# Block products one pair earlier in each gated block, with the token sums moved to GpSimd

**Profiler page.** The page is one execution under the profiler, slowest core; times in us unless marked ns, Lnnn a source line. Parts: engine busy times, 40 slices in busy tenths (PEclk is TensorE's granted clock), DMA queues, the critical chain, the costliest instruction groups (busy, mean ns, idle before and its releaser), DMA issues.

```text
span 2675.4 us, 37108 instructions
## 1 busy us (share of the span) xinstructions
PE 2651.2 (99%) x14953; PEld 2317.0 (87%) x14953; DVE 1762.9 (66%) x2177; ACT 1081.5 (40%) x1497; POOL 71.2 (3%) x119
## 2 busy tenths in 40 slices
PE   8999999999999999999999999999999999999999
PEld 7888988888888888888878999988899988888998
DVE  7677563586666765667567776867676654676775
ACT  5555532332223422224465434445353432453433
POOL 1000000000000000000400000000000000000000
PEclk9999999999999999999999999999999999999999
DMA  4111232565565365654213233323233222232332
GB/s 144 63 63 63 75 99 94 183 202 199 200 208 191 132 209 196 217 189 143 79 48 95 95 95 111 99 91 95 95 111 109 97 94 95 79 111 87 119 95 79
DMA packets 257929, 324.33 MB, mean 121 GB/s; under 512 B 5766, under 2 KB 248708, under 8 KB 249604
## 3 DMA queue, kind: packets, MB, share of 16 engines
q1 hardware_dynamic: 245904, 245.12, 28.5%
q0 software_dynamic: 9216, 75.50, 7.7%
q10 hardware_dynamic: 2676, 1.84, 0.3%
HBM read 320.34 MB, written 2.10 MB: 121 GB/s over the span
## 4 chain that ended last, share of the span: by engine, by line
PE 92%; DVE 5%; ACT 2%; issue 1%; DMA 1%; ACTq 0%; DVEq 0%; SPq 0%
PE po L749 17%; PE po L751 17%; PE po L750 17%; PE po L1121 5%; PE po L1122 5%; PE po L1123 5%; PE po L919 2%; PE pm L949 2%; PE po L921 2%; PE po L920 1%; PE po L818 1%; PE pm L1123 1%; PE pm L1122 1%; PE pm L1121 1%; PE po L820 1%
## 5 line engine op out<-in xcount | busy, mean ns | idle before, releaser
L2264 DVE TENSOR_TENSOR w_lo<-w_raw,w_hi 128x1024 fp32r<-128x1024 f32 x364 | 432.9, 1221 | 186.6 <-ACT w_hi L1504 181.1
L1504 ACT ACTIVATE w_hi<-w_raw 128x1024 fp32r<-128x1024 f32 x326 | 329.2, 1050 | 541.4 <-PE po L751 529.6
L749 PE MATMUL po<-b_hi,w_hi 128*128 128x512 f32 x1008 | 392.8, 390 | 0.0
L750 PE MATMUL po<-b_lo,w_hi 128*128 128x512 f32 x1008 | 392.2, 389 | 0.0
L751 PE MATMUL po<-b_hi,w_lo 128*128 128x512 f32 x1008 | 392.2, 389 | 0.0
L749 PE MATMUL po<-a_hi,w_hi 128*128 128x512 f32 x976 | 380.4, 390 | 1.9 <-DVE w_lo L2264 1.9
L751 PE MATMUL po<-a_hi,w_lo 128*128 128x512 f32 x976 | 379.7, 389 | 0.0
L750 PE MATMUL po<-a_lo,w_hi 128*128 128x512 f32 x976 | 379.7, 389 | 0.0
L751 PEld LDWEIGHTS po<-b_hi,w_lo 128*128 128x128 f32 x1008 | 189.2, 188 | 39.6
L750 PEld LDWEIGHTS po<-b_lo,w_hi 128*128 128x128 f32 x1008 | 189.3, 188 | 38.8
L749 PEld LDWEIGHTS po<-b_hi,w_hi 128*128 128x128 f32 x1008 | 189.3, 188 | 38.7
(11 more groups left out here) (473 smaller groups left out, 5725.5 us busy)
## 6 DMA issues: line engine op xcount, KB each, us to landing
ada_in<-in_w_ada_dram POOLq DMA_DIRECT2D x64, 1152.0 KB, 5.5
w_raw<-in_ffn_wg_dram SPq DMA_DIRECT2D x44, 1024.0 KB, 5.4
w_raw<-in_ffn_wu_dram SPq DMA_DIRECT2D x44, 1024.0 KB, 5.4
w_raw<-in_w_ff_dram SPq DMA_DIRECT2D x32, 1024.0 KB, 5.2
w_raw<-in_ffn_wd_dram SPq DMA_DIRECT2D x32, 1024.0 KB, 5.0
w_raw<-in_w_in_dram SPq DMA_DIRECT2D x27, 1024.0 KB, 5.1
w_raw<-in_ffn_wd_dram SPq DMA_DIRECT2D x16, 768.0 KB, 4.2
w_raw<-in_w_in_c_dram SPq DMA_DIRECT2D x12, 1024.0 KB, 5.0
```

What stands on the lines that cost most here:

```text
L749: pe.matmul(o, wh, hi[:, k, :], start=(k == ks[0]), stop=False)
L750: pe.matmul(o, wh, lo[:, k, :], start=False, stop=False)
L1504: act.activation(w_hi[:, s, part], w_raw[:, s, part], ACT.Copy).then_inc(hi_done, 1)
L2264: dve.tensor_tensor(w_lo[:, s, part], w_raw[:, s, part], w_hi[:, s, part].bitcast(F32), ALU.subtract).then_inc(lo_done, 1)
```

**Timings so far.**

| what | before |
|---|---|
| median of 3 runs | 2677.77 us (2676.28 to 2677.91) |
| profiled execution | 2677.21 us, span 2675.4 us |
| granted TensorE clock | 1.00 |
| busy share | PE 99%, PEld 87%, DVE 66%, ACT 40%, POOL 3% |
| DVE, one weight `lo` (L2887), 128 x 1024 | 1.22 us |
| DVE, one block sum (L2911), 128 x 512 | 0.69 us |
| DVE, four pieces of one token `lo` (L2945, L2950) | 1.68 us and 1.67 us |
| DVE, token `lo` of the fourth sum (L2954) | 1.22 us |
| DVE, `b_lo` of a pair (L2964); first-block sum (L2988) | 1.22 us; 0.42 us |
| DVE, one of the eight raw token sums (L2923), 128 x 512 | 0.68 us |
| ACT, one weight `hi` (L1913), 128 x 1024 | 1.06 us |
| ACT, loading the table for Silu (L2013) | 1.28 us |
| POOL, a TENSOR_TENSOR of 128 x 512 (L687; L721) | 1.34 us; 1.29 us |

**Computes.**

```
D_MODEL, SEQ, D_FF_2 = 1024, 512, 2816

def swiglu(h, wg, wu, wd):
    return (jax.nn.silu(h @ wg) * (h @ wu)) @ wd

for l in range(2):
    h = modulated_norm(x, norm_g[l, 0], sh1, sc1)
    x = x + 0.5 * g1 * swiglu(h, ffn_wg[l, 0], ffn_wu[l, 0], ffn_wd[l, 0])
    ...
    h = modulated_norm(x, norm_g[l, 2], sh3, sc3)
    x = x + 0.5 * g3 * swiglu(h, ffn_wg[l, 1], ffn_wu[l, 1], ffn_wd[l, 1])
```

**Change tried.** Only the first pair of the three blocks stays plain; the second goes in block products as well. The eight raw token sums leave VectorE's queue and run on GpSimd behind the norm. The `hi` and `lo` of the first, third and fourth token sums, and the last two sums of up weights with batches 5 and 7, move into `seven_taken` of the opening pair, between its first results. ScalarE makes batches 1, 2, 4 and 6 ahead of the Silu of the first pair; VectorE makes `opening_blocks` ahead of that pair's multiply.

```diff
@@ -110,7 +110,7 @@
     assert U_END % 2 == 0
 
     SEVEN = [(0, 1), (1, 0), (1, 1)]
-    PLAIN_PAIRS = 2
+    PLAIN_PAIRS = 1
 
     def seven_from(l, j, g):
         if (l, j) not in SEVEN:
@@ -354,6 +354,7 @@
         s_x_dve = [sem(f"block_lo_dve{b}") for b in range(1, 6)]
         s_x_sum = sem("block_sums_dve")
         s_y_act, s_y_dve, s_y_pe = sem("seven_act"), sem("seven_dve"), sem("seven_pe")
+        s_t_pool = sem("token_sums_pool")
         s_t_act, s_t_dve = sem("token_sums_act"), sem("token_sums_dve")
         s_o_pe, s_o_dve, s_o_act = sem("out_pe"), sem("out_dve"), sem("out_act")
 
@@ -450,8 +451,9 @@
         y_act = Steps(s_y_act, ["u1g", "u1u", "u2g", "u2u", "u3g", "u3u", "silu21", "silu22", "silu1"], reps=n_seven)
         y_dve = Steps(s_y_dve, ["c11g", "c11u", "c22g", "c22u", "c12g", "mul21", "mul22", "c12u", "mul1"], reps=n_seven)
         y_pe = Steps(s_y_pe, ["p1g", "p2g", "p1u", "p2u", "p6g", "p6u", "p7g", "p7u", "p4g", "p4u"], reps=n_seven)
-        t_dve = Steps(s_t_dve, ["step", "r1", "r3", "r2", "r4", "lo2", "lo3", "lo4", "lo1"], reps=len(SEVEN))
-        t_act = Steps(s_t_act, ["hi2", "hi3", "hi4", "hi1"], reps=len(SEVEN))
+        t_pool = Steps(s_t_pool, ["r1", "r3", "r2", "r4"], reps=len(SEVEN))
+        t_dve = Steps(s_t_dve, ["step", "lo2", "lo1", "lo3", "lo4"], reps=len(SEVEN))
+        t_act = Steps(s_t_act, ["hi2", "hi1", "hi3", "hi4"], reps=len(SEVEN))
 
         TILES = [(h, i) for h in range(3) for i in range(NT)] + [(3, i) for i in reversed(range(NT))]
 
@@ -721,6 +723,32 @@
                 pool.tensor_tensor(pu[:, g, :], src, pu[:, g, :], ALU.subtract)\
                     .then_inc(s_win, win_pool.one(f"pf{g}"))
 
+            def token_sums(l, j):
+
+                e = SEVEN.index((l, j))
+                pool.wait_ge(s_n_dve, norm_dve[f"{l}{2 * j}"].after(f"t{DK - 1}b"))
+
+                def both(step, out_, a, b, op):
+                    for m in range(2):
+                        ins = pool.tensor_tensor(out_(m), a(m), b(m), op)
+                    ins.then_inc(s_t_pool, t_pool.one(step))
+
+                def summed(buf):
+                    return lambda m: buf[:, 2 * m:2 * m + 2, :]
+
+                def rows_of(first, half):
+                    return lambda m: row_pairs[first + m][:, :, H[half]]
+
+                both("r1", summed(t1_raw), rows_of(0, 1), rows_of(0, 0), ALU.subtract)
+                both("r3", summed(t_raw[:, 1]), rows_of(2, 1), rows_of(0, 1), ALU.subtract)
+                pool.wait_ge(s_t_pool, t_pool.after("r3", e))
+                both("r2", summed(t_raw[:, 0]), summed(t_raw[:, 1]), rows_of(0, 0), ALU.add)
+                pool.wait_ge(s_t_pool, t_pool.after("r2", e))
+                both("r4", summed(t_raw[:, 2]), rows_of(2, 0), summed(t_raw[:, 0]), ALU.subtract)
+
+            for l, j in SEVEN:
+                token_sums(l, j)
+
         @block.tensor
         def _(pe):
             def product(slot, un, kc, hi, lo, wait_k=None, ks=None, between=None):
@@ -1916,17 +1944,21 @@
                 else:
                     ins.then_inc(hi_done, 2)
 
-            def sums_hi(l, j):
-
-                e = SEVEN.index((l, j))
+            def second_sum_hi(l, j):
+
                 shift = norm_cols(f"{l}{2 * j}")[1]
-                act.wait_ge(s_t_dve, t_dve.after("r4", e))
                 for k in range(4):
                     ins = act.activation(t_hi[:, 0, k, :], t_raw[:, 0, k, :], ACT.Identity, bias=shift[:, 4 + k:5 + k])
                 ins.then_inc(s_t_act, t_act.one("hi2"))
+
+            def third_sum_hi(l, j):
+
+                act.wait_ge(s_t_dve, t_dve.after("step", SEVEN.index((l, j))))
                 for k in range(4):
                     ins = act.activation(t_hi[:, 1, k, :], t_raw[:, 1, k, :], ACT.Identity, bias=small[:, 40 + k:41 + k])
                 ins.then_inc(s_t_act, t_act.one("hi3"))
+
+            def fourth_sum_hi():
                 act.activation(t_hi[:, 2], t_raw[:, 2], ACT.Copy).then_inc(s_t_act, t_act.one("hi4"))
 
             def first_sum_hi(l, j):
@@ -1943,6 +1975,7 @@
                 un = U_FFN[l, j, g] + 2 * i
                 w = SEVEN_FIRST[l, j, g] + i
                 head = i == seven_from(l, j, g)
+                opening = head and g == 0
                 more = i + 1 < GROUPS[g] // 2
 
                 def ahead(batch):
@@ -1962,9 +1995,15 @@
                     hidden_hi(l, j, g, i - 1)
                     act.wait_ge(s_y_dve, y_dve.after("c12u", w - 1))
                 elif g == 0:
+                    first_sum_hi(l, j)
                     act.wait_ge(out_taken[1], un + 2)
                     hidden_hi(l, j, g, i - 1)
+                    third_sum_hi(l, j)
                 kept("u1u", 1, 2, "p1u")
+                if opening:
+                    fourth_sum_hi()
+                    block_hi(5, l, j, g, i)
+                    block_hi(7, l, j, g, i)
                 ahead(1)
                 kept("u2g", 0, 0, "p6g")
                 if not head:
@@ -2005,25 +2044,18 @@
 
             def seven_group(l, j, g, n):
 
-                for i in range(seven_from(l, j, g)):
-                    un = U_FFN[l, j, g] + 2 * i
+                if g == 0:
+                    un = U_FFN[l, j, g]
+                    e = SEVEN.index((l, j))
                     done(un)
-                    if i == 0:
-                        act.wait_ge(s_t_dve, t_dve.after("r4", SEVEN.index((l, j))))
+                    for batch in (1, 2, 4, 6):
+                        block_hi(batch, l, j, g, 1)
+                    act.wait_ge(s_t_pool, t_pool.after("r2", e))
                     act.activation(ev[:, 0, :], po[:, 0, :, :].rearrange("p b n -> p (b n)"), ACT.Silu)\
                         .then_inc(out_taken[0], 2)
-                    if i + 1 < PLAIN_PAIRS:
-                        weight_hi(un + 2, s=0)
-                        weight_hi(un + 3, (0,), s=1)
-                        act.wait_ge(out_taken[1], un + 4)
-                        hidden_hi(l, j, g, i)
-                        weight_hi(un + 3, (1,), s=1)
-                        if i == 0:
-                            sums_hi(l, j)
-                        continue
-                    for batch in (1, 2, 4, 6, 5, 3, 7):
-                        block_hi(batch, l, j, g, i + 1)
-                    first_sum_hi(l, j)
+                    second_sum_hi(l, j)
+                    block_hi(3, l, j, g, 1)
+                    act.wait_ge(s_t_pool, t_pool.after("r4", e))
                 for i in range(seven_from(l, j, g), n // 2):
                     seven_taken(l, j, g, i)
                 if g + 1 < len(GROUPS):
@@ -2910,47 +2942,31 @@
                     out_, a, b, op = raw_block(s, 1, 0), raw_block(s, 1, 0), raw_block(s, 1, 1), ALU.add
                 dve.tensor_tensor(out_, a, b, op).then_inc(s_x_sum, x_sum.one(step))
 
-            def raw_sums(l, j):
-
-                e = SEVEN.index((l, j))
+            def shift_step(l, j):
+
                 shift = norm_cols(f"{l}{2 * j}")[1]
                 dve.tensor_tensor(small[:, 40:44], shift[:, 4:8], shift[:, 0:4], ALU.subtract)\
                     .then_inc(s_t_dve, t_dve.one("step"))
-                dve.wait_ge(s_n_dve, norm_dve[f"{l}{2 * j}"].after(f"t{DK - 1}b"))
-
-                def both(step, out_, a, b, op):
-                    for m in range(2):
-                        ins = dve.tensor_tensor(out_(m), a(m), b(m), op)
-                    ins.then_inc(s_t_dve, t_dve.one(step))
-
-                def summed(buf):
-                    return lambda m: buf[:, 2 * m:2 * m + 2, :]
-
-                def rows_of(first, half):
-                    return lambda m: row_pairs[first + m][:, :, H[half]]
-
-                both("r1", summed(t1_raw), rows_of(0, 1), rows_of(0, 0), ALU.subtract)
-                both("r3", summed(t_raw[:, 1]), rows_of(2, 1), rows_of(0, 1), ALU.subtract)
-                dve.wait_ge(s_t_dve, t_dve.after("r3", e))
-                both("r2", summed(t_raw[:, 0]), summed(t_raw[:, 1]), rows_of(0, 0), ALU.add)
-                dve.wait_ge(s_t_dve, t_dve.after("r2", e))
-                both("r4", summed(t_raw[:, 2]), rows_of(2, 0), summed(t_raw[:, 0]), ALU.subtract)
-
-            def sums_lo(l, j):
-
-                e = SEVEN.index((l, j))
+
+            def second_sum_lo(l, j):
+
                 shift = norm_cols(f"{l}{2 * j}")[1]
-                dve.wait_ge(s_t_act, t_act.after("hi2", e))
+                dve.wait_ge(s_t_act, t_act.after("hi2", SEVEN.index((l, j))))
                 for k in range(4):
                     ins = dve.scalar_tensor_tensor(t_lo[:, 0, k, :], t_raw[:, 0, k, :], shift[:, 4 + k:5 + k],
                                                    t_hi[:, 0, k, :].bitcast(F32), ALU.add, ALU.subtract)
                 ins.then_inc(s_t_dve, t_dve.one("lo2"))
-                dve.wait_ge(s_t_act, t_act.after("hi3", e))
+
+            def third_sum_lo(l, j):
+
+                dve.wait_ge(s_t_act, t_act.after("hi3", SEVEN.index((l, j))))
```

(42 more changed lines are left out.)

**After the run.** Slower: a run takes 1.3% more time than it did.

The changed kernel takes 2713.22 us (median of 4 runs, 2712.4 to 2714.46) against 2677.84 us before: 1.0134 times as long, interval 1.0121 to 1.0147, so 35.4 us slower. The forecast of 2697 us had the side right and not much more than half of the size.

A forecast was written before the change was run, and what follows sets the result against it. TensorE was taken to bound the kernel almost everywhere, but VectorE's chain to delay each changed block's opening. A delay of 6.4 us per block, 19 in all, on the earlier time gave 2697 us, range 2687 to 2704.

The forecast's parts named there:

- the side: Whole kernel: slower by over 0.2%, chance 0.87; within 0.2%, 0.08; faster by over 0.2%, 0.05.
- the forecast's sum of 6.4 us per block, 19 in all: Second pair's fourth up product in each changed block: starts at 1506.9 instead of 1500.48, 6.4 us later, 19 in all.
- GpSimd's sums, 1.3 us each, end near 1452 and hold nobody: Raw token sums moved off VectorE to GpSimd: 1.3 us each, done near 1452, delaying no engine.
- the 0.12 us pitch: Block products on TensorE: 168 matmuls of 256 columns at 0.12 us each take 20.2 us per pair.
- a saving of 1.7 us per block: Second pair of each changed block: plain pair takes 21.9 us, block products 20.2, so 1.7 us saved per block.
- the first `lo` would start at 1452.0: VectorE's chain at the opening: starts when unit 0 is done, about 1450.7, plus one ScalarE hi, so 1452.0.
- TensorE would wait three times per block: Opening of each changed block: waits of about 2.4 us (Silu), 4 (ScalarE copy) and 4.5 (fourth up product).
- The chain itself: VectorE from batch 1's lo to batch 7's with token lo parts: about 24 us, to 1476.1; fourth up product at 1486.7.
- the middle wait: TensorE at the opening: about 4 us for a ScalarE copy behind batches 5 and 7.
- the first wait: TensorE at the opening: about 2.4 us for the Silu behind four weight copies and the table load.
- the 0.6 and 0.7 us that it counted: TensorE's old waits, 0.6 us at the plain pair's start; both go if VectorE's chain has more room.
- The best case: Three changed blocks: about 7 us saved, kernel 2670 us, if VectorE's chain has room; faster by over 0.2%, chance 0.05.

The follow-up runs named there:

- six kernels: The kernel before, the changed kernel, and four variants of the changed one (no GpSimd reads; that with few block sums; Silu sooner; sums on VectorE): medians 2677.26 to 2714.4 us.

**Why the forecast had the side right and the size wrong.**

**The cause of the slowdown.** A block's opening pair, the first in block products, is not paced by TensorE but by a chain across the engines. VectorE makes seven `lo` parts and eight weight sums and now the token sums' `lo` parts among them, ScalarE the `hi` part ahead of each. Then the up slot is loaded again (5.5 us), and then come the next pair's batch 2 and two sums, ahead of ScalarE's copy that lets the pair's last product but one start, the fourth up product. In six kernels that product started 11.7 to 12.0 us after batch 7's `lo`, the last of the seven. The change begins this chain as soon as the first product unit is done (1452.0) and gives TensorE only the rest of the first pair, until 1458, to cover it, where before a plain pair of 21.9 us lay over it. The block product saves 1.7 us over the plain pair; the waits cost far more: TensorE stood 6.8, 2.3 and 3.3 us in the first changed block. Of the 36 us that the kernel lost, 22.6 stay when the overlap of GpSimd and VectorE is removed (GpSimd filling the places with zero instead of adding: 2699.9 us), and the other 13.4 go. The 22.6 are put down to the order of work: the forecast's sum of 6.4 us per block, 19 in all, rests on that order alone, and with the fills the fourth up product started at 1486.84, where that sum had 1486.7. No run put the order back with the sums left on GpSimd, so this share rests on that agreement and not on a run of its own.

**The step that failed** was the sentence that GpSimd's sums, 1.3 us each, end near 1452 and hold nobody. It took a duration measured while VectorE was elsewhere and set it beside a VectorE that never paused. In the trace after, the first GpSimd sum lay for 8.66 us, until VectorE's work for the norm was done; the last ended at 1461.5; and between 1452 and 1461.5 VectorE's block sums took 1.66 us instead of 0.69 and its `lo` parts 1.60 and 2.29 us instead of 1.22. With fills in place of the sums the 0.69 us came back, the fourth up product moved from 1491.36 to 1486.84, and 13.4 us of the kernel went. That is most of the 16 us by which the forecast fell short. It is a hold-up between the two engines when both read SBUF. The Trainium skill, SBUF — State Buffer, section "Who interferes with whom", says that a VectorE instruction with two SBUF inputs contends with a GpSimd instruction that reads SBUF, and not with one that only writes. The traces agree on both: VectorE's block sums took 1.66 us beside GpSimd's adds; and beside the fills, which were over by 1446, VectorE's `a_lo` parts with two SBUF inputs kept the 1.41 and 2.73 us of the kernel before, and the fills took 0.5 us each where the first add had lain open.

**A term that was missing**: TensorE's clock. The forecast used the 0.12 us pitch throughout. Behind a wait of 6.84 us matmuls ran at a 0.21 us pitch, and the window from 1460 to 1470 shows a granted clock of 0.66, a mix of the 1.2 and 2.4 GHz levels. The stretch from the opening pair's fourth up product to the next pair's took 21.7 us in the first and third changed blocks instead of 20.2, but 20.2 in the second. So about 3 us are left from this in the changed kernel; by the same count the run with the fills lost 4.5. Sum for the three blocks: 19.0 forecast, 13.9 by which the fourth up product came later than forecast (4.7, 4.6 and 4.6), 3.0 for the clock, 35.9 us in all; the kernel lost 35.4. No run here held the clock up on purpose, so this share rests on the traces alone.

**What held.** The side; that a saving of 1.7 us per block could not pay for a longer opening; that the first `lo` would start at 1452.0 (measured 1452.03); and that TensorE would wait three times per block. The chain itself was priced well: with the fills batch 7's `lo` ended at 1476.1, as forecast, though the middle wait was 2.3 us and not 4. The 3 us by which the forecast of 2697 us lies under the run with the fills are no more than the clock's share, 4.5 us in that run. That the first wait, for the Silu behind four weight copies, is not the loss was shown: with the Silu ahead of two of the copies it fell from 6.8 to 2.7 us, 3.7 us of waiting for VectorE's product came right behind, and the time stayed at 2714.4 us. The forecast also left out a wait that the change could have removed: besides the 0.6 and 0.7 us that it counted, TensorE stood 1.2 us in the opening pair of each block of the kernel before (at 1487.77 in the first). The best case was thus worth about 13 us and not 7.

**What stays open.** How much of the 22.6 us is VectorE's amount of work. With the opening pair's block sums cut to 8 of 128 columns, about 4 us of work per block less, only 5.7 us of the kernel came back: VectorE then waited nearly 2 us more for ScalarE's copies and the Silu, and in one of the three blocks a load took 7.2 us instead of 5.4. Both chains would have to be shortened, and that was not tried. Why the lower clock followed some waits and not others is open too.

**What to carry to other kernels.**

When work moves to GpSimd, price it beside what VectorE does at that moment, not by its duration alone: here GpSimd's adds and VectorE's two-input instructions lengthened each other, and the one on the critical chain paid. Before a cheaper form of a product is begun earlier, add up the preparation between the event that lets it begin and the last operand; the product that used to cover it is what is given up. The largest wait of a trace can be a symptom of a longer chain: if removing it moves the next milestone by nothing, look for the milestone that all variants keep at the same distance.

**What the runs showed of the hardware that was not expected.**

- One GpSimd TENSOR_TENSOR of 128 x 512 lay open for 8.66 us beside an unbroken row of VectorE instructions with two SBUF inputs, and the next two took 1.3 us each. It ended with VectorE's 128 x 4 instruction, which took 1.26 us instead of 0.16. Once VectorE came back to a GpSimd already in its sums, the two took turns: 1.66 us for VectorE's 0.69, 1.6 to 1.7 for GpSimd's 1.3. VectorE's `lo` parts of 1.22 us became longer by about what was left of GpSimd's running sum: the one at 1452.03, beside a sum that ended at 1452.55, took 1.60 us, the one at 1460.32, beside a sum that ended at 1461.52, took 2.29.
- After idle stretches of 2.3 to 6.8 us of TensorE its matmuls of 256 columns often ran at a pitch of 0.21 us for some microseconds before they returned to 0.12, with a granted clock of 0.83 to 0.95 in the later windows of 10 us. Not always: in the second changed block behind 2.96 us of waiting, and in the first one with GpSimd's fills behind 2.34 us, the pitch stayed at 0.12.
